# Retention's gate by tanh from PSUM, its inverse root by a guess and Newton steps on GpSimd, its norm ten steps later

## The chip, the cores and the metric

The kernel runs on the 8 cores of one Trainium2 chip, as one program without exchange between the cores: each core computes 128 of the 1024 rows of the output and reads all weights itself. The metric is the device time of the slowest core in microseconds (us).

## The reference, cut to what matters

One decoder layer. Two token mixers read one input projection: a sparse attention (16 heads, three branches) and a retention (4 heads with values 256 wide). The change touches the end of the retention only, its norm over each head and its gate:

```python
g_r = z[..., ...]                                  # 1024 columns of the projection, the gate's logits
ret = _retention(q_r, k_r, v_r)                    # (rows, 4 heads, 256)
ret = (ret - jnp.mean(ret, -1, keepdims=True)) * lax.rsqrt(jnp.var(ret, -1, keepdims=True) + EPS)
y_r = (jax.nn.silu(g_r.astype(jnp.float32)) * ret.reshape(B, S, -1)).astype(x.dtype)
m_a, m_b = jnp.split(jax.nn.sigmoid(m_logit), 2, axis=-1)
mix = (m_a * (y_a @ w_branch_a[l]) + m_b * (y_r @ w_branch_b[l])) @ w_out[l]
```

The rows are normed before the projection; the kernel projects the rows as they are and multiplies the result by the row's factor `rs_own` afterwards, so the logits are `rs_own * ps`.

## The kernel before, in words

Every engine runs its own list, written out by hand in the order in which the functions are called, and waits at semaphores. Nothing reorders it: an instruction that waits holds up all that stands behind it on its engine.

There are four stages. Stages 1 and 2 project keys, values and queries. Stage 3 is the attention, 64 steps long (`stage3_pe`, `stage3_act`, `stage3_dve`, `stage3_pool`, each a loop over `s`). Stage 4 is the mixing, the output projection and the FFN, in which weights stream in.

A step `s` of stage 3 is: PE transposes a group of probabilities into one of two PSUM banks (L1230); ACT copies it out (`probs_act`, L1302, tile `probs_T_hi`); DVE writes what is left of it (`probs_dve`, L1308, `probs_T_lo`, semaphore `pt_lo`). PE's step `s` waits for DVE's step `s - 2` (`pt_lo`, `s - 1`), since there are two banks. Every second step PE multiplies probabilities by values (`pv_pe`, L1248), and every other one it makes new scores (`scores_pe`, L1206 to L1209), for which DVE finds the maximum (L1406, L1408) and ACT the exponential (`exp_act`, L1317). Two heads, a pair, take 8 steps. After a pair DVE adds its parts (`pair_sum_dve`, L1348 and L1357, semaphore `y_sum`; PE's first product of the next pair waits for it), GpSimd adds the halves (`pair_add`, L1366, semaphore `y_T`, in its step 11, 19, ...), and ACT copies that (`pair_hi_act`, L1342, waits for `y_T`, in its step 13, 21, ...).

In the gaps of the steps PE works on fillers (`fill_pe`, the table `FILL_TO`): the projections of the retention's gate (j = 0, 1), of the merge gates (2 to 5) and branch b (6, 7). Each uses one PSUM bank, F_BANK; ACT copies it out (`fill_act`, L1338), which frees it (`fill_out`) for the next. The gate's halves are copied in ACT's steps 0 and 9.

GpSimd (POOL) makes the low halves of the fillers' weights in halves of a block (`half_split_pool`, L314), weighs the probabilities (`weigh_pool`, L1431, in its steps 3, 7, 11, ..., after DVE's `row_weight`, L1422), and copies queries (`query_pool`, L995, steps 1, 5, 9, ...).

The retention's results (`ret`, `ret_y` in the rows) are there as stage 3 begins. DVE takes their statistics in its steps 2 to 6. In ACT's step `NORM_AT` = 9, `norm_act` comes at 11 to 14, and GpSimd's product with the gate (`norm_pool`, L1114, semaphore `r_y`) in its step 13. At the end of PE's step 26 (`TURN_AT[0]`) `early_rows_pe` transposes the product (L1498); it waits for `r_y`.

Of the kernel before, what the change touches and what calls it, by code (L numbers as in the profile page):

```python
# [95 lines left out]
def layer(nc, xt_d, x_d, w_d, const_d, rope_d, pad_d, gain_d, out_d):  # L96
    with ExitStack() as ctx:
# [20 lines left out]
        aqscale = tile(ctx, "att_query_scale", [1])  # L118
# [584 lines left out]
        bn, agg, ln_ve, ln_std, ln_rs, ret_ln = (  # L703
            sem("ret_bn"), sem("ret_agg"), sem("ret_var"), sem("ret_std"), sem("ret_rstd"), sem("ret_normed"))
# [212 lines left out]
        def stage2_act(act):  # L917
# [20 lines left out]
            act.wait_ge(q_scale, 1)  # L938
# [222 lines left out]
        fill_out, r_silu, r_y = sem("fill_out"), sem("ret_silu"), sem("ret_y_done")  # L1161
# [293 lines left out]
        def stage3_dve(dve):  # L1455
            for s in range(STEPS):
                if s % 2 == 1 and s >= 3 and s - 2 + 8 <= STEPS:
# [483 lines left out]
```

## Time and profile before

| | |
|---|---|
| median of 3 runs | 506.3 us (505.11 to 506.86) |
| profiled execution, its own time | 505.94 us |
| its span, slowest core (4) | 504.1 us; the others 496.5 to 503.0 us |
| outside the span | 1.8 us |
| share of the span busy, core 4 | PE 92%, DVE 70%, ACT 62%, POOL 48% |
| stage 3 on core 4 | from about 234 to 370 us |

The rows below are of core 4. Busy PE is matmuls in flight, so its share is no measure of its speed. Times of starts are microseconds from the start of the span.

### The profile page before, as it was taken

To read this page: it belongs to the slowest core of one execution; us is meant where nothing else is said; L and a number is where in the kernel's file an instruction comes from. 1 tells how busy PE (TensorE), PEld (TensorE's weight loads), DVE (VectorE), ACT (ScalarE), POOL (GpSimd) and SP (SyncE) were. 2 spreads that over 40 slices of the span, in tenths; PEclk is the share of its full clock that TensorE was granted. 3 is DMA by queue.
4 is the path that set the end of the run, shared out by engine and by line. 5 is a ranking of instruction groups with operands and counts; after the bars stand their busy time and mean duration, and the time that the engine had idled before them with its cause. 6 is when DMAs were issued, how large, how long until landed. Compare 5 with 4: busy or idle time off the path is not lost.

```text
span 504.1 us, 6784 instructions; the slowest of 8 cores (496.5 to 504.1 us)
## 1 busy us (share of the span) xinstructions
PE 465.6 (92%) x2461; PEld 389.4 (77%) x2461; DVE 351.5 (70%) x522; ACT 310.7 (62%) x496; POOL 241.2 (48%) x223
## 2 busy tenths in 40 slices
PE   0988999999999989999979999999989699999995
PEld 0766888888887869998858888888775477888774
DVE  1658657456346978875775777677667799888784
ACT  2556343343225475777979788787775758666682
POOL 1249747446344318949496888585971300000000
PEclk9999999999999989999987999999999799999999
DMA  7966220220125599924221422444569999999971
GB/s 166 299 243 239 84 85 1 85 83 1 42 80 187 171 294 286 298 105 166 85 92 77 145 106 94 158 168 168 183 234 310 368 297 317 333 343 341 345 267 42
DMA packets 15617, 93.08 MB, mean 185 GB/s; under 512 B 2016, under 2 KB 2144, under 8 KB 6240
## 3 DMA queue, kind: packets, MB, share of 16 engines
q1 hardware_dynamic: 14400, 88.67, 52.1%
q0 software_dynamic: 1184, 3.98, 3.2%
q8 instruction: 20, 0.33, 0.3%
q14 instruction: 13, 0.11, 0.1%
HBM read 90.25 MB, written 0.52 MB: 180 GB/s over the span
## 4 chain that ended last, share of the span: by engine, by line
PE 55%; DVE 13%; DMA 12%; ACT 10%; issue 4%; POOL 3%; SPq 2%; DVEq 0%; ACTq 0%; POOLq 0%
PE ps L331 15%; PE ps L333 14%; PE ps L332 14%; DMA rope_tables<-rope 4%; DMA w_raw_ring<-weights 4%; DVE w_lo_ring L327 4%; DMA gain_rows<-gains 3%; PE ps L1248 2%; PE ps L1230 2%; ACT w_hi_ring L284 2%; DVE probs_T_lo_even L1308 2%; ACT w_hi_ring L290 2%; PE ps L1209 1%; PE ps L755 1%; DVE neg_max L1406 1%
## 5 line engine op out<-in xcount | busy, mean ns | idle before, releaser
L327 DVE TENSOR_TENSOR w_lo_ring<-w_raw_ring,w_hi_ring 128x2048 fp32r<-128x2048 f32 (+1 forms) x34 | 80.8, 2390 | 16.3 <-ACT w_hi_ring L284 16.2
L284 ACT ACTIVATE w_hi_ring<-w_raw_ring 128x2048 fp32r<-128x2048 f32 (+1 forms) x37 | 68.9, 1874 | 22.1 <-DMA w_raw_ring<-weights 22.1
L314 POOL TENSOR_TENSOR w_lo_ring<-w_raw_ring,w_hi_ring 128x1024 fp32r<-128x1024 f32 x30 | 71.3, 2390 | 0.9 <-ACT w_hi_ring L290 0.5
L331 PE MATMUL ps<-w_hi_ring,x_T_hi_odd 128*128 128x512 f32 (+2 forms) x172 | 65.6, 381 | 2.6 <-DVE w_lo_ring L327 2.6
L332 PE MATMUL ps<-w_hi_ring,x_T_lo_odd 128*128 128x512 f32 (+2 forms) x172 | 64.4, 375 | 0.0
L333 PE MATMUL ps<-w_lo_ring,x_T_hi_odd 128*128 128x512 f32 (+2 forms) x172 | 64.3, 374 | 0.0
L545 DVE SCALAR_TENSOR_TENSOR ret_state_pre<-ps,const_table,ret_state_pre 128x512 f32<-128x512 f32 x48 | 33.1, 751 | 30.2 <-PE ps L333 30.2
L331 PE MATMUL ps<-w_hi_ring,x_T_hi_even 128*128 128x512 f32 x64 | 25.6, 401 | 15.2 <-DVE w_lo_ring L561 13.3
L331 PEld LDWEIGHTS ps<-w_hi_ring,x_T_hi_odd 128*128 128x128 f32 x172 | 33.5, 195 | 8.0 <-DVE w_lo_ring L327 3.4
L1308 DVE TENSOR_TENSOR probs_T_lo_even<-ps,probs_T_hi_even 128x512 fp32r<-128x512 f32 x32 | 22.0, 686 | 24.0 <-ACT probs_T_hi_even L1302 24.0
L1431 POOL TENSOR_TENSOR probs_win_cmp<-probs_win_cmp,row_weight 128x640 f32<-128x640 f32 (+1 forms) x32 | 24.1, 776 | 29.7 <-DVE row_weight L1422 29.6
L331 PE MATMUL ps<-w_hi_ring,rows_T_hi 128*128 128x512 f32 x88 | 36.4, 414 | 1.8 <-DVE rows_T_lo L1523 1.4
L333 PEld LDWEIGHTS ps<-w_lo_ring,x_T_hi_odd 128*128 128x128 f32 x172 | 33.4, 194 | 5.8
L332 PEld LDWEIGHTS ps<-w_hi_ring,x_T_lo_odd 128*128 128x128 f32 x172 | 33.3, 194 | 4.6
L332 PE MATMUL ps<-w_hi_ring,rows_T_lo 128*128 128x512 f32 x88 | 35.1, 399 | 0.0
L333 PE MATMUL ps<-w_lo_ring,rows_T_hi 128*128 128x512 f32 x88 | 35.0, 398 | 0.0
L290 ACT ACTIVATE w_hi_ring<-w_raw_ring 128x1024 fp32r<-128x1024 f32 x30 | 31.7, 1060 | 1.9 <-DMA w_raw_ring<-weights 1.9
L1308 DVE TENSOR_TENSOR probs_T_lo_odd<-ps,probs_T_hi_odd 128x512 fp32r<-128x512 f32 (+1 forms) x32 | 17.6, 554 | 13.8 <-ACT probs_T_hi_odd L1302 13.7
L331 PEld LDWEIGHTS ps<-w_hi_ring,x_T_hi_even 128*128 128x128 f32 x64 | 12.3, 193 | 18.1 <-issue 13.3
L333 PE MATMUL ps<-w_lo_ring,x_T_hi_even 128*128 128x512 f32 x64 | 25.4, 397 | 0.0
L332 PE MATMUL ps<-w_hi_ring,x_T_lo_even 128*128 128x512 f32 x64 | 25.4, 397 | 0.0
L327 DVE TENSOR_TENSOR w_lo_last<-w_raw_last,w_hi_last 128x2048 fp32r<-128x2048 f32 x10 | 22.8, 2287 | 1.5 <-ACT w_hi_last L284 1.5
(333 smaller groups left out, 1346.8 us busy)
## 6 DMA issues: line engine op xcount, KB each, us to landing
w_raw_ring<-weights SPq DMA_DIRECT2D x51, 1024.0 KB, 7.4
w_raw_last<-weights SPq DMA_DIRECT2D x11, 1024.0 KB, 10.8
w_raw_late<-weights SPq DMA_DIRECT2D x6, 1024.0 KB, 10.6
x_rows<-x SPq DMA_DIRECT2D x8, 512.0 KB, 3.7
x_T_raw<-x_T SPq DMA_DIRECT2D x6, 512.0 KB, 4.6
w_raw_ring<-weights SPq DMA_DIRECT2D x4, 512.0 KB, 10.4
w_raw_more<-weights SPq DMA_DIRECT2D x2, 1024.0 KB, 9.4
gain_rows<-gains POOLq DMA_DIRECT2D x3, 512.0 KB, 9.1
```

The lines of the kernel that those rows point to most:

```text
L284: nc.scalar.activation(split_of(b)[0], raw_of(b), ACT.Copy).then_inc(block_hi, 1)
L290: done = nc.scalar.activation(split_of(b)[0][:, at], raw_of(b)[:, at], ACT.Copy)
L314: done = nc.gpsimd.tensor_tensor(lo[:, at], raw_of(b)[:, at], hi[:, at].bitcast(F32), ALU.subtract)
L327: nc.vector.tensor_tensor(lo, raw_of(b), hi.bitcast(F32), ALU.subtract).then_inc(block_lo, 1)
L331: nc.tensor.matmul(out, xh_, wh_, start=first, stop=False)
L332: nc.tensor.matmul(out, xl_, wh_, start=False, stop=False)
L333: return nc.tensor.matmul(out, xh_, wl_, start=False, stop=last)
L545: nc.vector.scalar_tensor_tensor(out=G[:, f, :], in0=ps[:, 5 + i % 3, :], scalar=g, in1=G[:, f, :], op0=ALU.mult, op1=ALU.add).then_inc(g_ ...
L1230: mm = nc.tensor.transpose(ps[0:w, T_BANK + s % 2, j * P:(j + 1) * P], (Ps if kind == "sel" else Pw)[:, p % 3, kb * P:kb * P + w], ident)
L1248: mm = nc.tensor.matmul(ps[:, O_BANK, at].rearrange("p (a n) -> p a n", a=2), v, part[u % 2][0:w, :, j * P:(j + 1) * P], start=g in (0, 2) ...
L1308: nc.vector.tensor_tensor(ptl[u % 2][:, s % 2, 0:w], ps[:, T_BANK + s % 2, 0:w], pth[u % 2][:, s % 2, 0:w].bitcast(F32), ALU.subtract).the ...
L1431: done = nc.gpsimd.tensor_tensor(x, x, w, ALU.mult)
```

## The change

The gate. `silu(z)` is written as `z/2 * (1 + tanh(z/2))`. ACT's copy of each half out of PSUM becomes a Tanh of PSUM with scale `rs_own/2`, and DVE (`gate_dve`, new, in its steps 0 and 9, ahead of the rest of the step) computes `(tanh + 1) * ps` from the same bank; only then is the bank free. The missing factor `rs_own/2` goes into the norm. The Silu over 1024 columns is gone.

The inverse root. ACT's Sqrt, DVE's reciprocal and DVE's last scalar_tensor_tensor are gone. DVE makes a first guess in eight instructions of one column each, in its step 6; GpSimd makes three Newton steps of four instructions on 4 columns (its steps 8, 9, 10), and folds mean and factor in with three more (step 11).

The norm. `NORM_AT` goes from 9 to 19: ACT's four `norm_act` stand in its steps 19 to 22 instead of 11 to 14, and `norm_pool` in GpSimd's step 23 instead of 13. PE's own list stays word for word the same.

```diff
@@ in stage 2: the half factors, ahead of qscale on DVE
+            for i, half in enumerate((0.5, -0.5)):
+                nc.vector.tensor_scalar(half_rs[:, i:i + 1], rs_own, half, None, ALU.mult).then_inc(q_scale, 1)
@@ norm_stats_dve
-            nc.vector.tensor_scalar(lnv[:, 0, :], mv[:, :, 1], EPS, None, ALU.add).then_inc(ln_ve, 1)
-
-        def norm_dve(dve):
-            dve.wait_ge(ln_std, 1)
-            nc.vector.reciprocal(lnv[:, 2, :], lnv[:, 1, :]).then_inc(ln_rs, 1)
-            dve.wait_ge(ln_rs, 1)
-            nc.vector.scalar_tensor_tensor(out=lnv[:, 0, :], in0=mv[:, :, 0], scalar=-1.0, in1=lnv[:, 2, :],
-                                           op0=ALU.mult, op1=ALU.mult).then_inc(ln_rs, 1)
+            for h in range(RH):
+                nc.vector.tensor_scalar(v_[:, h:h + 1], mv[:, h, 1:2], EPS, None, ALU.add).then_inc(ln_rs, 1)
+            for h in range(RH):
+                dve.wait_ge(ln_rs, RH)
+                nc.vector.tensor_scalar(r_[:, h:h + 1].bitcast(I32), v_[:, h:h + 1].bitcast(I32), -0.5, float(0x5f3759df),
+                                        ALU.mult, ALU.add).then_inc(ln_guess, 1)
+
+        def newton_pool(pool, i):
+
+            pool.wait_ge(*((ln_rs, RH + 4 * i) if i else (ln_guess, RH)))
+            nc.gpsimd.tensor_tensor(t_, r_, r_, ALU.mult).then_inc(ln_rs, 1)
+            pool.wait_ge(ln_rs, RH + 1 + 4 * i)
+            nc.gpsimd.tensor_tensor(t_, t_, v_, ALU.mult).then_inc(ln_rs, 1)
+            pool.wait_ge(ln_rs, RH + 2 + 4 * i)
+            nc.gpsimd.tensor_scalar(t_, t_, -0.5, 1.5, ALU.mult, ALU.add).then_inc(ln_rs, 1)
+            pool.wait_ge(ln_rs, RH + 3 + 4 * i)
+            nc.gpsimd.tensor_tensor(r_, r_, t_, ALU.mult).then_inc(ln_rs, 1)
+
+        def fold_pool(pool):
+
+            pool.wait_ge(ln_rs, RH + 4 * NEWTON)
+            nc.gpsimd.tensor_tensor(v_, r_, half_rs[:, 1:2].to_broadcast([P, RH]), ALU.mult).then_inc(ln_fold, 1)
+            nc.gpsimd.tensor_tensor(r_, r_, half_rs[:, 0:1].to_broadcast([P, RH]), ALU.mult).then_inc(ln_fold, 1)
+            pool.wait_ge(ln_fold, 2)
+            nc.gpsimd.tensor_tensor(v_, v_, mv[:, :, 0], ALU.mult).then_inc(ln_fold, 1)
...
-        NORM_AT, TURN_AT = FILLED_AT[1] + 1, (FILLED_AT[3] + 1, FILLED_AT[4] + 1)
+        NEWTON = 3
+        NORM_AT, TURN_AT = FILLED_AT[1] + 11, (FILLED_AT[3] + 1, FILLED_AT[4] + 1)
...
+            if FILLERS[j] == "gate":
+                nc.scalar.activation(glog[:, j * HALF:(j + 1) * HALF], ps[:, F_BANK, :], ACT.Tanh, scale=half_rs[:, 0:1]).then_inc(g_tanh, 1)
+                return
...
+        def gate_dve(dve, j):
+            at = slice(j * HALF, (j + 1) * HALF)
+            dve.wait_ge(g_tanh, j + 1)
+            nc.vector.scalar_tensor_tensor(out=glog[:, at], in0=glog[:, at], scalar=1.0, in1=ps[:, F_BANK, :],
+                                           op0=ALU.add, op1=ALU.mult).then_inc(fill_out, 1)
...
-                if s == NORM_AT:
-                    act.wait_ge(ln_ve, 1)
-                    nc.scalar.activation(lnv[:, 1, :], lnv[:, 0, :], ACT.Sqrt).then_inc(ln_std, 1)
-                    act.wait_ge(fill_out, 2)
-                    nc.scalar.activation(glog[:], glog[:], ACT.Silu).then_inc(r_silu, 1)
-                if s in range(NORM_AT + 2, NORM_AT + 2 + RH):
-                    norm_act(act, s - NORM_AT - 2)
+                if s in range(NORM_AT, NORM_AT + RH):
+                    norm_act(act, s - NORM_AT)
...
+                if s in range(4 + RH, 4 + RH + NEWTON):
+                    newton_pool(pool, s - 4 - RH)
+                if s == 4 + RH + NEWTON:
+                    fold_pool(pool)
```

On ACT, at the end of step 8 and in steps 9 to 11, there stands before (a name is what is written, `<-` what it is made from; L1338 copies the gate's second half out of PSUM, L1385 is the Sqrt and L1387 the Silu):

```order
L1338 ACTIVATE ret_gate<-ps,rstd 128x512
L1302 ACTIVATE probs_T_hi_even<-ps 128x512
L1317 ACTIVATE probs_sel,row_sum<-ps,neg_max 128x1024
L1385 ACT_TABLE_LOAD
L1385 ACTIVATE ret_ln<-ret_ln 128x4
L1387 ACT_TABLE_LOAD
L1387 ACTIVATE ret_gate<-ret_gate 128x1024
L1302 ACTIVATE probs_T_hi_odd<-ps 128x512 x2
L1317 ACT_TABLE_LOAD
L1317 ACTIVATE probs_win_cmp,row_sum<-ps,neg_max 128x640
L1317 ACTIVATE probs_win_cmp,row_sum<-ps,neg_max 128x64
L1106 ACTIVATE ret_y<-ret_y,ret_ln 128x256
```

and of the change, whose lines have other numbers (L1357 is the Tanh, L1325 and L1340 are what was L1302 and L1317):

```order
L1357 ACTIVATE ret_gate<-ps,half_rstd 128x512
L1325 ACTIVATE probs_T_hi_even<-ps 128x512
L1340 ACTIVATE probs_sel,row_sum<-ps,neg_max 128x1024
L1325 ACTIVATE probs_T_hi_odd<-ps 128x512 x2
L1340 ACTIVATE probs_win_cmp,row_sum<-ps,neg_max 128x640
L1340 ACTIVATE probs_win_cmp,row_sum<-ps,neg_max 128x64
```

Three table loads, the Sqrt and the Silu have left ACT's list here, and no load has come in with the Tanh.

On POOL, from the weighing of step 7 to that of step 11, there stands before:

```order
L1431 TENSOR_TENSOR probs_win_cmp<-probs_win_cmp,row_weight 128x64
L314 TENSOR_TENSOR w_lo_ring<-w_raw_ring,w_hi_ring 128x1024 x2
L995 CAST q_hi_one<-q_hi_lo 64x128
L1366 TENSOR_TENSOR att_y_T<-att_y_near,att_y_far 128x128
L1431 TENSOR_TENSOR probs_win_cmp<-probs_win_cmp,row_weight 128x640
```

and of the change (L315, L996 and L1398 are what was L314, L995 and L1366; the four rows of the third Newton step, which repeat those of the second, stand between the last two):

```order
L315 TENSOR_TENSOR w_lo_ring<-w_raw_ring,w_hi_ring 128x1024
L1110 TENSOR_TENSOR ret_ln<-ret_ln 128x4
L1112 TENSOR_TENSOR ret_ln<-ret_ln 128x4
L1114 TENSOR_SCALAR ret_ln<-ret_ln 128x4
L1116 TENSOR_TENSOR ret_ln<-ret_ln 128x4
L315 TENSOR_TENSOR w_lo_ring<-w_raw_ring,w_hi_ring 128x1024
L996 CAST q_hi_one<-q_hi_lo 64x128
L1110 TENSOR_TENSOR ret_ln<-ret_ln 128x4
L1112 TENSOR_TENSOR ret_ln<-ret_ln 128x4
L1114 TENSOR_SCALAR ret_ln<-ret_ln 128x4
L1116 TENSOR_TENSOR ret_ln<-ret_ln 128x4
...
L1398 TENSOR_TENSOR att_y_T<-att_y_near,att_y_far 128x128
```

Twelve small instructions have come in ahead of the pair's sum (`att_y_T`), each waiting for the one before it.

In POOL's step 23 the product with the gate (L1136) now stands between the weighing and the query's copy:

```order
L1458 TENSOR_TENSOR probs_win_cmp<-probs_win_cmp,row_weight 128x640
L1458 TENSOR_TENSOR probs_win_cmp<-probs_win_cmp,row_weight 128x64
L1136 TENSOR_TENSOR ret_y<-ret_y,ret_gate 128x1024
L996 CAST q_hi_one<-q_hi_lo 64x128
L315 TENSOR_TENSOR w_lo_ring<-w_raw_ring,w_hi_ring 128x1024
```

## Rows read from the trace of the kernel before

**Rows 1.** Stretches: length, busy us of PE, PEld, DVE, ACT, POOL, clock, DMA share, GB/s.
```profile
234.29:250.82 16.53, 16.02 (x103) 13.82 (x102) 12.30 (x31) 14.34 (x29) 8.38 (x8) 1.00 0.35 128
250.82:275.07 24.25, 19.97 (x103) 16.41 (x102) 16.09 (x35) 19.54 (x37) 19.72 (x15) 0.79 0.25 88
275.07:290.80 15.73, 15.60 (x101) 13.37 (x100) 11.59 (x31) 12.45 (x28) 13.86 (x13) 1.00 0.38 133
```

**Rows 2.** ACT in order of time (start, duration; in brackets idle before, releaser).
```profile
254.53 1.28 ACT L1385 ACT_TABLE_LOAD   x1
...
257.34 1.06 ACT L1387 ACTIVATE ret_gate<-ret_gate 128x1024 f32<-128x1024 f32 x1
...
259.39 1.28 ACT L1317 ACT_TABLE_LOAD   x1
...
264.54 0.60 ACT L1106 ACTIVATE ret_y<-ret_y,ret_ln 128x256 f32<-128x256 f32 x1 [2.67 <-DVE ret_ln L1101]
```

**Rows 3.** PE in order of time.
```profile
235.75 0.63 PE L1230 MATMUL ps<-const_table,probs_sel 128*128 128x128 f32 x4 [0.17 <-DVE probs_T_lo_even L1308]
...
259.75 0.63 PE L1230 MATMUL ps<-const_table,probs_win_cmp 128*128 128x128 f32 x4 [1.92 <-DVE probs_T_lo_odd L1308]
...
262.22 0.63 PE L332 MATMUL ps<-w_hi_ring,x_T_lo_odd 128*128 128x512 f32 x1
...
265.64 1.09 PE L1230 MATMUL ps<-const_table,probs_win_cmp 128*128 128x128 f32 x4 [2.36 <-DVE probs_T_lo_odd L1308]
```

**Rows 4.** DVE in order of time.
```profile
249.08 1.43 DVE L1095 TENSOR_SCALAR ret_ln<-ret_mean_var 128x4 f32<-128x4 f32 x1
...
255.59 0.28 DVE L1357 TENSOR_TENSOR att_y_far<-ps,att_y_parts 64x128 f32<-64x128 f32 x1
...
260.59 3.91 DVE L1101 SCALAR_TENSOR_TENSOR ret_ln<-ret_mean_var,ret_ln 128x4 f32<-128x4 f32 x1
```

**Rows 5.** POOL in order of time.
```profile
207.21 1.12 POOL L1148 CAST sel_v_hi_lo<-sel_v_rows 128x1024 fp32r<-128x1024 f32 x1
...
257.70 1.50 POOL L1431 TENSOR_TENSOR probs_win_cmp<-probs_win_cmp,row_weight 128x640 f32<-128x640 f32 x2
259.16 4.67 POOL L314 TENSOR_TENSOR w_lo_ring<-w_raw_ring,w_hi_ring 128x1024 fp32r<-128x1024 f32 x2
...
264.03 0.45 POOL L1366 TENSOR_TENSOR att_y_T<-att_y_near,att_y_far 128x128 f32<-128x128 f32 x1
```

**Rows 6.** The second pair's copy on ACT, and what PE's step 24 waits for.
```profile
287.44 0.30 ACT L1342 ACTIVATE rows_T_hi<-att_y_T 128x128 fp32r<-128x128 f32 x1
...
288.21 0.42 DVE L1308 TENSOR_TENSOR probs_T_lo_odd<-ps,probs_T_hi_odd 128x256 fp32r<-128x256 f32 x1 [0.80 <-ACT probs_T_hi_odd L1302]
...
290.16 0.60 PE L1230 MATMUL ps<-const_table,probs_sel 128*128 128x128 f32 x4
```

**Rows 7.** Gate product now (step 13), POOL's step 23, PE's step 26.
```profile
273.05 2.39 POOL L1114 TENSOR_TENSOR ret_y<-ret_y,ret_gate 128x1024 f32<-128x1024 f32 x1
...
293.85 1.51 POOL L1431 TENSOR_TENSOR probs_win_cmp<-probs_win_cmp,row_weight 128x640 f32<-128x640 f32 x2
...
296.24 0.66 PE L1498 MATMUL ps<-const_table,ret_y 128*128 128x128 f32 x4 [0.43 <-ACT merge_gates L1338]
```

**Rows 8.** Instructions by line (ns min/median/max), and two POOL groups (busy us, mean ns).
```profile
L545 DVE SCALAR_TENSOR_TENSOR ret_state_pre<-ps,const_table,ret_state_pre x48: 749/751/753, 59.1 to 159.9; 128x512 f32<-128x512 f32 x48
L1422 DVE TENSOR_SCALAR row_weight<-row_sum_inv,gates x48: 195/214/217, 226.3 to 359.3; 128x1 f32<-128x1 f32 x48
...
L1431 POOL TENSOR_TENSOR probs_win_cmp<-probs_win_cmp,row_weight 128x64 f32<-128x64 f32 x16 | 4.7, 296 | 0.0
...
L1935 POOL MEMSET const-bfloat16-1.0<- 128x1 bf16 x1 | 0.1, 96 | 0.0
```

**Rows 9.** The end: busy time of a stretch; what SP's queue waited for.
```profile
400.00:450.00 50.00, 49.36 (x212) 40.04 (x213) 46.06 (x37) 35.71 (x31) 0.00 (x0) 0.96 0.98 327
...
SPq L280 <- PE ps L333: 319.2, 60, 19.6
```

More of the change, by code:

```diff
@@ L15 @@
 FR = mybir.dt.float32r
+I32 = mybir.dt.int32
 ALU = mybir.AluOpType
@@ L117, in layer @@
         qscale = tile(ctx, "query_scale", [RH])
-        aqscale = tile(ctx, "att_query_scale", [1])
+        aqscale, half_rs = tile(ctx, "att_query_scale", [1]), tile(ctx, "half_rstd", [2])
         tot = tile(ctx, "row_stats", [16])
@@ L702, in layer @@
         in_done, im_out, o_done, o_out = sem("ret_inner_done"), sem("ret_inner_out"), sem("ret_o_done"), sem("ret_o_out")
-        bn, agg, ln_ve, ln_std, ln_rs, ret_ln = (
-            sem("ret_bn"), sem("ret_agg"), sem("ret_var"), sem("ret_std"), sem("ret_rstd"), sem("ret_normed"))
+        bn, agg, ln_guess, ln_rs, ln_fold, ret_ln = (
+            sem("ret_bn"), sem("ret_agg"), sem("ret_rstd_guess"), sem("ret_rstd_steps"), sem("ret_rstd_folded"), sem("ret_normed"))
         rs_own = rstd[:, OWN:OWN + 1]
@@ L937, in stage2_act @@
             act.wait_ge(multiplied, n_mult(B_QR + 1))
-            act.wait_ge(q_scale, 1)
+            act.wait_ge(q_scale, 3)
             for h in range(RH):
@@ L1087, in stage2_dve @@
             weights_dve(dve, 1, 1)
+        v_, t_, r_ = (lnv[:, i, :] for i in range(3))
         def norm_stats_dve(dve):
@@ L1094, in norm_stats_dve @@
             dve.wait_ge(agg, RH)
-            nc.vector.tensor_scalar(lnv[:, 0, :], mv[:, :, 1], EPS, None, ALU.add).then_inc(ln_ve, 1)
-        def norm_dve(dve):
-            dve.wait_ge(ln_std, 1)
-            nc.vector.reciprocal(lnv[:, 2, :], lnv[:, 1, :]).then_inc(ln_rs, 1)
-            dve.wait_ge(ln_rs, 1)
-            nc.vector.scalar_tensor_tensor(out=lnv[:, 0, :], in0=mv[:, :, 0], scalar=-1.0, in1=lnv[:, 2, :],
-                                           op0=ALU.mult, op1=ALU.mult).then_inc(ln_rs, 1)
+            for h in range(RH):
[19 more added lines that the diff above has]
+            nc.gpsimd.tensor_tensor(v_, v_, mv[:, :, 0], ALU.mult).then_inc(ln_fold, 1)
         def norm_act(act, h):
-            act.wait_ge(ln_rs, 2)
+            act.wait_ge(ln_fold, 3)
             nc.scalar.activation(ret[:, h, :], ret[:, h, :], ACT.Identity, bias=lnv[:, 0, h:h + 1],
@@ L1111, in norm_pool @@
             pool.wait_ge(ret_ln, RH)
-            pool.wait_ge(r_silu, 1)
+            pool.wait_ge(fill_out, 2)
             flat = ret[:].rearrange("p h e -> p (h e)")
@@ L1160, in layer @@
         g_exp, g_one, g_inv, g_ok = sem("gate_exp"), sem("gate_one"), sem("gate_sigmoid"), sem("gate_valid")
-        fill_out, r_silu, r_y = sem("fill_out"), sem("ret_silu"), sem("ret_y_done")
+        fill_out, g_tanh, r_y = sem("fill_out"), sem("ret_gate_tanh"), sem("ret_y_done")
         q_zero, q_one = sem("q_zeros_set"), sem("q_ones_set")
@@ L1335, in fill_act @@
             else:
-                dst, scale = (glog if FILLERS[j] == "gate" else mlog)[:], rs_own
+                dst, scale = mlog[:], rs_own
             at = j - FILLERS.index(FILLERS[j])
             nc.scalar.activation(dst[:, at * HALF:(at + 1) * HALF], ps[:, F_BANK, :], ACT.Copy, scale=scale).then_inc(fill_out, 1)
+        def gate_dve(dve, j):
[3 more added lines that the diff above has]
+                                           op0=ALU.add, op1=ALU.mult).then_inc(fill_out, 1)
         def pair_hi_act(act, pair):
@@ L1456, in stage3_dve @@
             for s in range(STEPS):
+                for j in range(FILLERS.count("gate")):
+                    if s - 1 == FILLED_AT[j]:
+                        gate_dve(dve, j)
                 if s % 2 == 1 and s >= 3 and s - 2 + 8 <= STEPS:
@@ L1473, in stage3_dve @@
                     norm_stats_dve(dve)
-                if s == NORM_AT + 1:
-                    norm_dve(dve)
             pair_sum_dve(dve, HEADS // 2 - 1)
```

## The prediction

> **What bounds the kernel now.** I read the busy time by stretch first, cut at the starts of ACT's steps 0, 8, 16 and 24, so that each stretch is one pair of heads. PE is in flight for nearly the whole of the first and the third (16.02 of 16.53 us, 15.60 of 15.73), while DVE and ACT have room: there PE's list sets the pace. The second takes 24.25 us, with PE in flight for 19.97 of them and a granted clock of 0.79 [rows 1]. It holds the same 103 matmuls as the first. That is the place of the change, and 24.25 - 16.53 = 7.7 us is what something costs there.
>
> What it is, the engines in order of time say. ACT loads a table, does the Sqrt, loads another, does the Silu over 1024 columns (1.06 us), comes back to two steps of attention and loads the exponential's table again; a load takes 1.28 us, and there are three [rows 2]. PE meanwhile waits 1.92 us for DVE's `probs_T_lo`, which waits for ACT's copy [rows 3]. Then DVE's scalar_tensor_tensor on 4 columns takes 3.91 us [rows 4], ACT waits 2.67 us for it [rows 2], and PE 2.36 us, for the `probs_T_lo` that stands behind it on DVE [rows 3]. After the first wait PE's matmuls of 512 columns take 0.63 us, at the lower level, 1.2 GHz.
>
> On the 3.91 us: it ends when POOL's run of products from 259.16 to 264.48 does [rows 4, 5], and it reads two tensors from SBUF. DVE's scalar_tensor_tensor with one operand in PSUM takes 749 to 753 ns in all of 48 cases [rows 8]. The Trainium skill (Advanced Engine Details and Errata, GPSIMD Details) says that GpSimd shares an interface with DVE, in conflict with DVE instructions that have two SBUF inputs or run in a two-port mode; the rows agree. By that rule the new gate instruction, with one tensor in SBUF and one in PSUM, costs the 0.75 us that the rows give and not another 3.9.
>
> After stage 3 the weights' stream takes over: DMA share 0.98, with PE in flight as well. But SP's queue has waited 319.2 us in total for PE to free the ring's slots [rows 9], so the stream starts when stage 3 lets it. I take a gain in stage 3 to reach the end whole.
>
> **The change part by part,** in microseconds at the end of stage 3 on core 4, the slowest.
>
> *Removed: -7.7.* Sqrt, Silu, three table loads and the two DVE instructions at their place. The list of ACT shows no load with the Tanh. The direct removals on ACT are 3 x 1.28 + 1.06 and a wait of 2.67, together 7.6 [rows 2]; the excess of the stretch is 7.7 [rows 1]. Both ways agree, and I take the stretch. At the least, if only PE's two waits go and the low clock stays, it is 4.3.
>
> *Tanh for Copy: 0.* Same columns, same bank, a scale pointer in both.
>
> *gate_dve in step 0: +0.2.* One instruction of 0.75 [rows 8] between ACT's copy and the freeing of the bank. DVE is idle while ACT makes the copies, so most is covered, but PE's step 2 waits for DVE's step 0 with 0.17 us of idleness already [rows 3]. Between 0 and 0.75; near the lower end, as the idleness ahead of it is larger than the work.
>
> *gate_dve in step 9: +0.7.* Here DVE is busy without a pause up to the pair's sum, whose last part ends at 255.87 [rows 4], and PE's first product of the next pair waits for that. What DVE does ahead of it comes out on PE. From 0 to 0.75.
>
> *DVE's step 6: 0.* Eight instructions of one column for one that took 1.43 behind a POOL product [rows 4]. One-column instructions took at most 217 ns, in 48 cases all over stage 3 [rows 8]: at most 1.7 for eight. The two for the half factors in stage 2 are the same, at most 0.4; I take nothing, as they stand among DVE's longer work.
>
> *Newton steps on POOL: +1.5.* Here the order counts. Twelve instructions, each waiting for the one before, come in ahead of the first pair's `pair_add`, and ACT waits for that sum in its step 13. Before, it ended at 264.48 [rows 5], and ACT, held up by the stall, came later than that. Without the stall ACT comes early: the second pair's copy stands 287.44 - 275.07 = 12.4 us after the start of its stretch [rows 6, 1], so the first is wanted at 250.82 + 0.2 + 0.7 + 12.4 = 264.1. POOL doesn't get earlier, since it has a backlog at this place: it runs from 257.70 on without a pause, 4.67 of it on weights [rows 5]. No row has 4 columns on POOL. The bounds are the memset of one column, 0.10, and the product of 64 columns, 0.30 [rows 8]; with the semaphore between them I take 0.2, so 12 x 0.2 = 2.4. The sum comes at 264.48 + 0.2 + 2.4 = 267.1, and ACT waits 3.0 us. PE has some spare: in the next pair the `probs_T_lo` that its step 24 needs is there at 288.63, and it starts at 290.16 [rows 6], 1.5 later. So PE loses 3.0 - 1.5 = 1.5. With 0.10 it is 0.3; with 0.30 it is 2.7, and 1.0 more if ACT, at 12.45 of 15.73 us in a normal stretch [rows 1], catches up slowly. The three folding instructions in step 11 stand behind the weighing and hold up only weights that are wanted steps later: 0.
>
> *The norm on ACT in steps 19 to 22: +0.3.* Four activations of 0.60 [rows 2], 2.4 at most, in a stretch with 15.73 - 12.45 = 3.3 us free [rows 1]. Mostly covered.
>
> *The product with the gate in POOL's step 23: +1.5.* In step 13 it had steps to spare. Now it stands behind the weighing, which starts only when DVE's `row_weight` of its step 25 is there: 293.85, and ends at 295.36. Adding 2.39 gives 297.75, in the time of before. PE wants the product in its step 26, at 296.24 [rows 7]. Both times move together with the rest of the stage, so PE waits 1.5 us longer than its present 0.43. No cover: PE's list is the pace there. At the least 0, if PE itself is late.
>
> *Sum:* -7.7 + 0.2 + 0.7 + 1.5 + 0.3 + 1.5 = -3.5. Against the profiled execution's 505.9 that is 502.4. The median of the runs is 0.4 higher, so 502.8 in its terms.
>
> **The rivals.**
>
> *The whole stall comes back as time* (nothing of it is lost elsewhere). For it: PE's list is unchanged and the additions are small. Against it: the two waits above follow from the order on POOL. 506.3 - 7.5 = 498.8.
>
> *A first use on POOL, slower than before.* POOL has not yet done a tensor_scalar in this kernel. If its first one cost 6 us more, the pair's sum would come at 273, ACT would wait 9, PE 7.5 in place of 1.5: -3.5 + 6 = +2.5, so 508.8. It decides from about 3.5 us extra on. Against it: the first Cast on POOL took 1.12 us for 1024 columns [rows 5]. For it: no row shows this instruction. The Trainium skill (GPSIMD Engine Reference, section 2.1) speaks of some 6 us without a visible instruction at the first call of a freshly loaded kernel; for built-in operations the Cast's row shows none.
>
> *Clock.* The two new waits are each of the length after which PE fell to the lower level [rows 3]. The stall's stretch had 19.97 us in flight for matmuls that took 16.02 at the full clock [rows 1], 3.95 us for the low level. If the new waits bring all of that back, -3.5 + 3.95 = +0.4: 506.7, no change.
>
> *The tail takes it.* If the stream of weights were bound by its own rate since before the end of stage 3, the end would not move: 506.3. Against it is the long waiting of SP's queue for PE [rows 9].
>
> **How the numbers follow.** Forecast, 2 to 6 us gained: 0.58. Whole gain: 0.15. Clock or tail takes it: 0.14. Slower by POOL: 0.07, and by the upper ends of all the terms together, 0.06. A measurement of this kernel tells a change from none at about 0.3%, 1.5 us. So faster 0.75, the same 0.12, slower 0.13. The forecast's own range is 500.3 to 504.8. The range with the whole gain below and the lost gain above is 499.0 to 506.6.
>
> **What the changed profile would show.** Right: the stretch from ACT's step 8 to 16 at about 18 to 19 us, no table load in it, a granted clock near 1; DVE with no instruction over 1.3 us there; POOL's Newton instructions at 0.1 to 0.3 us; ACT's copy L1374 in step 13 waiting about 3 us for POOL's `att_y_T`; PE waiting 1.5 us or more ahead of the transposes of `ret_y`, for POOL's L1136. Wrong: a Newton instruction of microseconds, `gate_dve` at far more than 0.75, a stage 4 that is longer by what stage 3 lost, or neither of the two waits.

## The result: 3.6 us slower

The changed kernel took 509.4 us (median of 6 runs, 508.7 to 511.1), the kernel before 506.1 us (6 runs beside it). The ratio is 1.0072, 95% interval 1.0054 to 1.0090: slower by 0.5 to 0.9%, and 0.72% of 506 us is 3.6 us. The forecast was 502.8 us, and its range with the rivals ended at 506.6. The medians here and below are of all runs and the ratios of the fast ones alone, without those in which the cores of one die had a lower clock, so that a ratio can differ a little from the quotient of its medians, and f3_newton_later, with one fast run, has none.

The stretches first, cut at the starts of ACT's steps 0, 8, 16, 24 and 32, on core 4 as in [rows 1] (length, then busy us of PE, PEld, DVE, ACT, POOL, clock, DMA share, GB/s):

```profile
231.99:248.61 16.62, 15.98 (x103) 13.80 (x102) 12.49 (x39) 14.32 (x29) 7.43 (x8) 1.00 0.36 127
248.61:269.60 20.99, 18.09 (x114) 15.24 (x112) 12.25 (x32) 12.53 (x29) 20.08 (x28) 1.00 0.28 102
269.60:286.08 16.48, 14.84 (x95) 12.47 (x94) 11.58 (x31) 14.11 (x33) 14.24 (x15) 1.00 0.36 127
286.08:305.87 19.79, 17.06 (x102) 15.09 (x102) 12.28 (x32) 13.95 (x32) 17.27 (x15) 0.91 0.28 99
```

The second stretch is 3.3 us shorter than the 24.25 of [rows 1], with POOL busy for 20.08 of its 20.99 us. The third is 0.75 longer. The fourth takes 19.79; before it took 16.88:

```profile
290.80:307.68 16.88, 16.45 (x107) 14.32 (x106) 12.19 (x32) 13.86 (x30) 14.33 (x15) 1.00 0.33 114
```

On ACT no table load stands in the second stretch any more (start, duration, idle before, releaser). One long wait does, and PE's wait follows from it:

```profile
261.39 0.19 ACT L1340 ACTIVATION_READ_ACCUMULATOR probs_sel<-ps,neg_max 128x1 f32 x1
265.47 0.31 ACT L1374 ACTIVATE rows_T_hi<-att_y_T 128x128 fp32r<-128x128 f32 x1 [3.89 <-POOL att_y_T L1398]
```

```profile
266.82 0.63 PE L1253 MATMUL ps<-const_table,probs_sel 128*128 128x128 f32 x4 [2.44 <-DVE probs_T_lo_odd L1331]
```

POOL in the same time, on core 4, up to the sum that ACT waits for:

```profile
256.96 2.40 POOL L315 TENSOR_TENSOR w_lo_ring<-w_raw_ring,w_hi_ring 128x1024 fp32r<-128x1024 f32 x1
259.32 0.19 POOL L1110 TENSOR_TENSOR ret_ln<-ret_ln 128x4 f32<-128x4 f32 x1
259.59 0.20 POOL L1112 TENSOR_TENSOR ret_ln<-ret_ln 128x4 f32<-128x4 f32 x1
259.89 0.18 POOL L1114 TENSOR_SCALAR ret_ln<-ret_ln 128x4 f32<-128x4 f32 x1
...
260.31 2.38 POOL L315 TENSOR_TENSOR w_lo_ring<-w_raw_ring,w_hi_ring 128x1024 fp32r<-128x1024 f32 x1
262.64 0.28 POOL L996 CAST q_hi_one<-q_hi_lo 64x128 fp32r<-64x128 f32 x1
262.89 0.19 POOL L1110 TENSOR_TENSOR ret_ln<-ret_ln 128x4 f32<-128x4 f32 x1
...
264.84 0.20 POOL L1116 TENSOR_TENSOR ret_ln<-ret_ln 128x4 f32<-128x4 f32 x1
264.99 0.45 POOL L1398 TENSOR_TENSOR att_y_T<-att_y_near,att_y_far 128x128 f32<-128x128 f32 x1
```

A Newton instruction takes 0.18 to 0.20 us, and the next Newton instruction starts 0.27 to 0.30 us after it. The first four fill the time from 259.32 to 260.31 and the other eight that from 262.89 to 264.99: twelve are 3.1 us. POOL has no other pause here. The counterpart of [rows 7], core 4, on POOL and on PE:

```profile
290.58 2.34 POOL L1136 TENSOR_TENSOR ret_y<-ret_y,ret_gate 128x1024 f32<-128x1024 f32 x1
```

```profile
293.06 1.08 PE L1530 MATMUL ps<-const_table,ret_y 128*128 128x128 f32 x4 [2.73 <-POOL ret_y L1136]
```

Stage 3, from ACT's step 0 to its step 63, takes 135.0 us in the mean of the eight cores, 133.6 before: a loss of 1.4 where 3.5 were to be won. And there is a second loss, ahead of the change. Stage 3 begins at 233.9 us in the mean of the cores; before it began at 231.5. Not one instruction of stage 1 differs. But PE's products there do, by duration. Two groups before, core 0, from 60 to 150 us (count, busy us, mean ns, idle):

```profile
L333 PE MATMUL ps<-w_lo_ring,x_T_hi_odd 128*128 128x512 f32 x48 | 18.7, 389 | 0.0
L333 PE MATMUL ps<-ret_k_lo,x_rows_hi 128*128 128x512 f32 x35 | 13.6, 389 | 0.0
```

and after:

```profile
L334 PE MATMUL ps<-w_lo_ring,x_T_hi_odd 128*128 128x512 f32 x48 | 19.0, 396 | 0.0
L334 PE MATMUL ps<-ret_k_lo,x_rows_hi 128*128 128x512 f32 x33 | 12.8, 389 | 0.0
```

All six groups that multiply `x_T` with 512 columns of the ring went from 389 to 396 ns; the groups of `ret_k` with `x_rows` didn't move. The clock is 1.00 in both. Such a product starts before the one ahead of it ends, so the distance from one start to the next is what counts for the time: it went from 227 to 234 ns as well (median of core 0, between 50 and 150 us). There are 468 such products in the trace ahead of stage 3, so 7 ns each is up to 3.3 us, enough for the 2.4.

One thing had moved for them. The new tile `half_rstd`, of two columns, takes 32 bytes per partition in the program's allocations and stands ahead of `row_stats`. Every tile behind it starts 32 bytes higher (`x_T_hi_odd` at 105120 in place of 105088), while the ring, ahead of it, stays (`w_hi_ring` at 49280). A second set of weight slots, `w_hi_more` and `w_lo_more`, lies behind `x_T_hi_odd` and moved with it. Its twelve products of 512 columns kept their time; here four of them after the change, core 0:

```profile
L334 PE MATMUL ps<-w_lo_more,x_T_hi_odd 128*128 128x512 f32 x4 | 1.6, 389 | 0.0
```

### The profile page after: what moved, and what is told of

It reads as the page before. It is cut to its first block, busy times and chain, and to the rows that moved or that the text cites. A ratio compares the mean times of both kernels' runs of the same rounds, so it can differ in the third digit from the quotient of the medians.

```text
span 507.5 us, 6803 instructions; the slowest of 8 cores (500.6 to 507.5 us)
## 1 busy us (share of the span) xinstructions
PE 467.1 (92%) x2461; PEld 388.4 (77%) x2461; DVE 346.8 (68%) x531; ACT 305.2 (60%) x491; POOL 244.4 (48%) x238
## 4 chain that ended last, share of the span: by engine, by line
PE 54%; DMA 13%; DVE 12%; POOL 9%; ACT 6%; issue 3%; SPq 2%; DVEq 0%; ACTq 0%; POOLq 0%
PE ps L332 15%; PE ps L334 14%; PE ps L333 14%; DMA w_raw_ring<-weights 5%; DMA rope_tables<-rope 4%; POOL w_lo_ring L315 4%; DMA gain_rows<-gains 3%; DVE w_lo_ring L328 3%; PE ps L1253 2%; PE ps L1271 2%; ACT w_hi_ring L285 1%; PE ps L756 1%; PE ps L1232 1%; DVE probs_T_lo_even L1331 1%; POOL probs_win_cmp L1458 1%
## 5 line engine op out<-in xcount | busy, mean ns | idle before, releaser
L328 DVE TENSOR_TENSOR w_lo_ring<-w_raw_ring,w_hi_ring 128x2048 fp32r<-128x2048 f32 (+1 forms) x34 | 79.2, 2344 | 16.1 <-ACT w_hi_ring L285 16.0
L315 POOL TENSOR_TENSOR w_lo_ring<-w_raw_ring,w_hi_ring 128x1024 fp32r<-128x1024 f32 x30 | 71.3, 2388 | 1.8 <-ACT w_hi_ring L291 1.7
L332 PEld LDWEIGHTS ps<-w_hi_ring,x_T_hi_even 128*128 128x128 f32 x64 | 12.4, 194 | 17.9 <-issue 13.1
```

The costliest lines, as they stand in the source:

```text
L315: done = nc.gpsimd.tensor_tensor(lo[:, at], raw_of(b)[:, at], hi[:, at].bitcast(F32), ALU.subtract)
L328: nc.vector.tensor_tensor(lo, raw_of(b), hi.bitcast(F32), ALU.subtract).then_inc(block_lo, 1)
L332: nc.tensor.matmul(out, xh_, wh_, start=first, stop=False)
```

## First experiments: where the tiles lie, and the Newton steps ahead of the weighing

**e1_pad.** In the kernel before:

```
-        aqscale = tile(ctx, "att_query_scale", [1])
+        aqscale, unused = tile(ctx, "att_query_scale", [1]), tile(ctx, "unused", [2])
```

> The kernel before with one more tile of two columns that nothing reads, at the place where the changed kernel has half_rstd. The program's allocations then put row_stats and every tile behind it 32 bytes per partition further up, as in the changed kernel; the weight ring and the table of constants, which lie ahead, stay. Theory P (place): the 512-column products of x_T with blocks of the ring took 389 ns each before and 396 ns after, while those of ret_k with x_rows stayed at 389 to 391 ns, so the loss ahead of stage 3 is one of addresses. This kernel then shows 396 ns there, stage 3 starting about 2.4 us later (233.9 against 231.5 us), and 508.3 to 508.9 us in all. Rival R (the code): the loss comes with the changed kernel's own instructions or their places in the instruction memory; this kernel then shows 389 ns and 506.1 us.

Measured: 508.3 us against 505.7, ratio 1.0044 (1.0025 to 1.0064). Stage 3 starts at 233.7 us. Core 0, 60 to 150 us:

```profile
L333 PE MATMUL ps<-w_lo_ring,x_T_hi_odd 128*128 128x512 f32 x44 | 17.4, 396 | 0.0
L333 PE MATMUL ps<-ret_k_lo,x_rows_hi 128*128 128x512 f32 x38 | 14.8, 389 | 0.0
```

Theory P holds, rival R doesn't. Eight unused bytes per partition cost the kernel before 0.44%.

**e2_aligned.** In the changed kernel:

```
-        ... tile(ctx, "half_rstd", [2])
+        ... tile(ctx, "half_rstd", [16])
```

> The changed kernel with half_rstd of 16 columns (64 bytes) in place of 2: every tile behind it starts at a multiple of 64 bytes again, as before the change. Nothing else differs. Theory P: 389 ns for the products of x_T with the ring, stage 3 starting at 231.5 us, and about 2.4 us less than the changed kernel: 506.5 to 507.3 us, which is what stage 3's own sum of about +0.5 us leaves. Rival R: no difference from the changed kernel, 509.4 us.

Measured: 509.3 us against 505.7, ratio 1.0072 (1.0044 to 1.0100); the time that theory P gave was missed, and rival R's 509.4 was met for another reason. The row says why:

```profile
L334 PE MATMUL ps<-w_lo_ring,x_T_hi_odd 128*128 128x512 f32 x43 | 16.9, 394 | 0.0
```

A multiple of 64 bytes is not what counts: with a shift of 64 the products take 394 ns.

**e3_pad_ahead.** In the kernel before, the unused tile ahead of the ring:

```
+        unused = tile(ctx, "unused", [2])
         slots = weight_slots(ctx, "ring", 4)
```

> The kernel before with the same unused two columns ahead of the weight ring, so that the ring, the constants and all else lie 32 bytes further up together. Theory P in its first form (what counts is how the two operands of a product lie to one another, since ret_k and x_rows moved together and kept their 389 ns): 389 ns for x_T with the ring, and 506.1 us. Theory P in its second form (what counts is that an operand doesn't start at a multiple of 64 bytes): 396 ns or more for x_T with the ring, and 508.5 us or more.

Measured: 506.1 us against 505.7, ratio 1.0003 (0.9984 to 1.0022), stage 3 starting at 231.6 us.

```profile
L334 PE MATMUL ps<-w_lo_ring,x_T_hi_odd 128*128 128x512 f32 x47 | 18.3, 389 | 0.0
```

Here `x_T` lies where it lay in e1_pad, 32 bytes higher, and is fast, because the ring lies 32 bytes higher too. The first form of theory P holds: it is the distance between such a product's two operands that counts. It fits that `ret_k` and `x_rows`, and `x_T_hi_odd` and the slots `more`, which moved together in every kernel, never changed.

**e4_newton_early.** From e2_aligned, on POOL:

```
-                if s in range(4 + RH, 4 + RH + NEWTON):
-                    newton_pool(pool, s - 4 - RH)
-                if s == 4 + RH + NEWTON:
-                    fold_pool(pool)
+                if s == 2 + RH:
+                    for i in range(NEWTON):
+                        newton_pool(pool, i)
+                    fold_pool(pool)
```

> As e2_aligned, and the twelve Newton instructions and the three folds issued in POOL's step 6 in place of steps 8 to 11, so ahead of the weighing of step 7, for which POOL waits anyway, and no longer between it and pair_add. Theory N (the Newton stretch is what ACT waits for): ACT's wait for POOL's att_y_T of 3.9 us goes to under 1 us, stage 3 gains 1 to 2 us, and the time is 1 to 2 us under e2_aligned: about 505.2 us. Rival M: PE is behind at that place anyway by the work of the stretch, and the time is that of e2_aligned within 0.3 us.

Measured: 509.7 us, ratio 1.0080 (1.0055 to 1.0105), as e2_aligned within the interval, and in the trace a little worse: the stretch from step 8 takes 21.76 us in the mean of the cores, against 20.92. Neither number of theory N was met; rival M's was, roughly (0.4 us off where it gave 0.3). ACT and PE on core 4:

```profile
266.87 0.31 ACT L1374 ACTIVATE rows_T_hi<-att_y_T 128x128 fp32r<-128x128 f32 x1 [2.84 <-POOL att_y_T L1398]
```

```profile
261.58 0.72 PE L1253 MATMUL ps<-const_table,probs_win_cmp 128*128 128x128 f32 x4 [2.59 <-POOL probs_win_cmp L1458]
```

There was no time at this place in which POOL "waits anyway": it works from 245 to 273 us without a pause. The fifteen instructions now hold up the weighing of step 7 as well, for which PE waits 2.59 us, and then `pair_add`, so that ACT's copy comes 17.66 us into the stretch, and not 16.86 as in the changed kernel. Each instruction ahead of `pair_add` delays it, wherever it stands. POOL's own work is the bound of this stretch.

## Second experiments: no tile moved, and the two waits one by one

All four keep the two numbers in a tile that was there:

```
-        aqscale, half_rs = tile(ctx, "att_query_scale", [1]), tile(ctx, "half_rstd", [2])
+        aq = tile(ctx, "att_query_scale", [3])
+        aqscale, half_rs = aq[:, 0:1], aq[:, 1:3]
```

**f1_no_shift** has that edit alone.

> The changed kernel with its two numbers kept in columns 1 and 2 of the tile att_query_scale, which takes 32 bytes per partition for its one column anyway. No tile lies elsewhere than before the change. Two theories after e1_pad to e3_pad_ahead. P2 (what counts is how far x_T lies from the weight ring: 389 ns where neither or both had moved, 396 ns at 32 bytes, 394 ns at 64): 389 ns, stage 3 starting at 231.5 us, and 506.7 to 507.3 us. Rival R2 (part of the loss ahead of stage 3 is the code's, since e2_aligned took as long as the changed kernel): 389 ns, and still 508 us or more.

Measured: 506.4 us against 505.8, ratio 1.0016 (1.0000 to 1.0033).

```profile
L335 PE MATMUL ps<-w_lo_ring,x_T_hi_odd 128*128 128x512 f32 x45 | 17.5, 389 | 0.0
```

Theory P2 holds, rival R2 doesn't. Stage 3 starts at 231.4 us and takes 135.1, as in the changed kernel. So 1.0072 - 1.0016 = 0.56%, or 2.8 us (give or take 1.2, by the two intervals), of the result came from where tiles lie. What is left, 0.16%, can't be told from no change.

**f2_product_ahead** also has `NORM_AT = FILLED_AT[1] + 10` in place of `+ 11`.

> As f1_no_shift, and the norm one step earlier (ACT steps 18 to 21, gate product in POOL's step 22), so that the product stands ahead of the weighing of step 23, not behind it. Theory G: PE's wait for ret_y in step 26 (2.7 us in the changed kernel) goes to under 0.5 us, the weighing, put off by 2 us, has slack, and the time is 1.5 to 2.5 us under f1_no_shift. Rival: the weighing's delay makes PE wait for probs_win_cmp in its place, and the time stays.

Measured: 504.8 us, ratio 0.9978 (0.9963 to 0.9993). The stretch from step 24 goes from 19.6 to 16.70 us in the mean, which is what it was before the change (16.88). POOL's product with the weighing behind it, and PE's row, core 4:

```profile
286.77 2.40 POOL L1137 TENSOR_TENSOR ret_y<-ret_y,ret_gate 128x1024 f32<-128x1024 f32 x1
289.11 1.53 POOL L1459 TENSOR_TENSOR probs_win_cmp<-probs_win_cmp,row_weight 128x640 f32<-128x640 f32 x2
```

```profile
289.42 0.65 PE L1531 MATMUL ps<-const_table,ret_y 128*128 128x128 f32 x4 [1.00 <-ACT merge_gates L1365]
```

PE no longer waits for POOL there, but 1.00 us for ACT's copy of the merge gates. Theory G holds on the time; its "under 0.5 us" missed what is late next.

**f3_newton_later**, from f1_no_shift:

```
-                if s in range(4 + RH, 4 + RH + NEWTON):
-                    newton_pool(pool, s - 4 - RH)
-                if s == 4 + RH + NEWTON:
+                if s in range(12, 12 + NEWTON):
+                    newton_pool(pool, s - 12)
+                if s == 12 + NEWTON:
                     fold_pool(pool)
```

> As f1_no_shift, and the Newton steps in POOL's steps 12 to 14, the folds in step 15: behind pair_add and the weighing of step 11. In e4_newton_early POOL was busy without a break from 245 to 273 us, so that the twelve instructions (0.28 us from one to the next, 3.3 us in all) held up pair_add from any place ahead of it. Theory N2: with pair_add ahead of them ACT's wait for att_y_T (3.9 us in the changed kernel) goes under 1 us and stage 3 gains 0.8 to 2 us on f1_no_shift. Rival M2: the halves of blocks that POOL splits behind pair_add are late in its place and PE waits for them: no gain.

Measured: one time, 505.9 us, with the trace; what the move is worth is read from the stretches. The stretch from step 8 takes 17.9 us on every core, 3.1 less than in f1_no_shift, and ACT's wait is 0.83 us:

```profile
264.38 0.31 ACT L1375 ACTIVATE rows_T_hi<-att_y_T 128x128 fp32r<-128x128 f32 x1 [0.83 <-POOL att_y_T L1399]
```

Theory N2 holds, with more than it expected: stage 3 takes 132.5 us, 2.6 less than in f1_no_shift. The stretch from step 24 is instructive here, since its cores differ. Core 0, then core 4:

```profile
285.88:304.21 18.33, 15.31 (x101) 13.45 (x101) 12.29 (x32) 13.85 (x31) 17.10 (x17) 1.00 0.27 83
```

```profile
285.27:306.34 21.07, 18.04 (x101) 15.99 (x100) 12.47 (x32) 14.18 (x32) 17.96 (x17) 0.84 0.27 91
```

The work is the same and so is PE's wait for `ret_y` (3.02 and 3.04 us); on core 4 the granted clock fell behind it. Over the 24 cores of the changed kernel, f1_no_shift and f3_newton_later the stretch takes 18.3 us on six cores with a clock of 1.00, 19.6 to 19.9 on fourteen with 0.91, and 21.1 on four with 0.84. So, against the 16.9 of before, the wait for `ret_y` costs 18.3 - 16.9 = 1.4 us by itself, 2.9 with the clock at 0.91 and 4.2 at 0.84.

**f4_both** has both moves.

> As f1_no_shift with both moves, of f2_product_ahead and f3_newton_later. If G and N2 hold and add: 2.3 to 4.5 us under f1_no_shift, 502.5 to 504.7 us, and faster than the kernel before by 1.5 to 3.5 us. If only one holds, 505 to 506 us.

Measured: 503.6 us against 505.8, ratio 0.9947 (0.9932 to 0.9963): faster than the kernel before by 0.4 to 0.7%. The two gains add, less a new wait in ACT's step 18, since the folds are now late for the norm (core 4; stretch from step 16: 18.46 us in the mean, not 16.5):

```profile
271.32 0.60 ACT L1129 ACTIVATE ret_y<-ret_y,ret_ln 128x256 f32<-128x256 f32 x1 [3.55 <-POOL ret_ln L1125]
```

## Third experiments: the best order, one part alone, and the period

**g1_all_moved**, from f3_newton_later; the later call in the step is dropped:

```
                 if s % 4 == 3 and s + 6 < STEPS:
+                    if s == NORM_AT + RH:
+                        norm_pool(pool)
                     weigh_pool(pool, next_part(s - 1)[0])
```

> As f3_newton_later (no tile shifted, Newton in POOL's steps 12 to 14, folds in step 15, norm in ACT's steps 19 to 22), and in POOL's step 23 the gate product stands ahead of the weighing. In f4_both ACT waited 3.53 us at the first norm, put at step 18, for the folds (stretch from step 16 to 24: 18.46 us); with the norm at step 19 f3_newton_later had 16.74 us there. Theory: the stretches are 17.9, 16.7 and 16.7 us from steps 8, 16 and 24, stage 3 takes 129.3 us, and the time is 1.3 to 2 us under f4_both, so 501.5 to 502.3 us and about 4 us under the kernel before. Rival: with ACT further ahead the folds are as late against it as in f4_both; the stretch from 16 stays at 18 us or more, and the time at 503.5 us.

Measured: 503.3 us against 507.9 on this chip, ratio 0.9916 (0.9899 to 0.9933): 4.3 us faster than before the change. The 501.5 to 502.3 us of the theory were missed, since the kernel before takes 2 us more on this chip; against f4_both the ratio fell by 0.0031, or 1.6 us, which is within the 1.3 to 2 that it gave. It held in its lengths (core 4):

```profile
246.02:263.91 17.89, 17.41 (x110) 14.80 (x108) 12.26 (x32) 12.52 (x29) 17.63 (x17) 1.00 0.36 119
263.91:280.64 16.73, 15.59 (x100) 13.16 (x99) 11.60 (x31) 14.21 (x33) 16.15 (x24) 1.00 0.38 126
280.64:297.54 16.90, 15.29 (x101) 13.43 (x101) 12.19 (x32) 13.96 (x32) 16.90 (x17) 1.00 0.35 111
```

**h1_gate_alone.** The kernel before with the gate's part alone; its core:

```
-                    act.wait_ge(fill_out, 2)
-                    nc.scalar.activation(glog[:], glog[:], ACT.Silu).then_inc(r_silu, 1)
...
             nc.vector.reciprocal(lnv[:, 2, :], lnv[:, 1, :]).then_inc(ln_rs, 1)
             dve.wait_ge(ln_rs, 1)
+            nc.vector.tensor_scalar(lnv[:, 2, :], lnv[:, 2, :], half_rs[:, 0:1], None, ALU.mult).then_inc(ln_rs, 1)
+            dve.wait_ge(ln_rs, 2)
```

> The kernel before with the gate's part of the change alone: Tanh in the fills, gate_dve on VectorE, the halved scale folded in by one more small instruction of norm_dve; Sqrt, the reciprocal and the norm stay where they were (ACT step 9 and steps 11 to 14), no tile is shifted. Theory B (a stall by busy time): Silu's 1.06 us and one of the table loads of 1.28 us leave ACT, gate_dve adds 0.7 us, and the stretch from step 8 to 16 goes from 23.56 to about 21.9 us; 504.2 us. Rival S (Sqrt's two loads, in and back out, make the stall by themselves, since the waits behind them hide the rest): the stretch stays over 23 us, and the time at 506 us.

Measured: 508.9 us against 507.9, ratio 1.0022 (1.0007 to 1.0036). The stretch from step 8 takes 23.9 us in the mean, no less than before (23.56). Two table loads are left and the Silu is gone, and nothing was won: theory B missed by 2 us. Rival S gave the right number but not the right reason. DVE and POOL, core 1, whose stretch starts at 250.8 us like that of core 4 in [rows 1], so that the times can be compared:

```profile
258.21 6.27 DVE L1103 TENSOR_SCALAR ret_ln<-ret_ln,att_query_scale 128x4 f32<-128x4 f32 x1
264.51 0.16 DVE L1105 SCALAR_TENSOR_TENSOR ret_ln<-ret_mean_var,ret_ln 128x4 f32<-128x4 f32 x1
```

```profile
257.68 1.50 POOL L1442 TENSOR_TENSOR probs_win_cmp<-probs_win_cmp,row_weight 128x640 f32<-128x640 f32 x2
259.14 4.66 POOL L315 TENSOR_TENSOR w_lo_ring<-w_raw_ring,w_hi_ring 128x1024 fp32r<-128x1024 f32 x2
263.75 0.28 POOL L996 CAST q_hi_one<-q_hi_lo 64x128 fp32r<-64x128 f32 x1
264.00 0.45 POOL L1379 TENSOR_TENSOR att_y_T<-att_y_near,att_y_far 128x128 f32<-128x128 f32 x1
```

DVE's instruction on 4 columns starts 2.4 us earlier than the one of [rows 4] and takes 2.4 us longer. It ends at 264.48, and POOL's unbroken run ends at 264.45; in the kernel before they ended at 264.50 and 264.48 [rows 4, 5]. The stall ended when POOL paused, whatever ACT did. So it is on seven of the eight cores before the change and on six here, to 0.03 us; on the other three DVE came free within 0.4 us of the end of POOL's run. The Trainium skill (Advanced Engine Details and Errata, GPSIMD Details) says that GpSimd shares an interface with DVE, in conflict with DVE instructions that have two SBUF inputs or run in a two-port mode; the trace agrees, here with 6.27 us for 4 columns. The instruction reads one tensor and a pointer, and which of the two conditions it met no run shows. That a held instruction waits for the whole run isn't a rule, though: the tensor_scalar of 1.43 us in [rows 4] ended at 250.51, as one of POOL's products ended and the next began. And no run takes away the two DVE instructions alone, so what the table loads would cost without them is open.

**p128_pad and p256_pad.** As e1_pad with 32 and with 64 unused columns.

> The kernel before with an unused tile of 32 columns (128 bytes) where e1_pad has 2. It asks for the period of the effect of place. If distances count by 128 bytes: 389 ns for x_T with the ring and no loss. If the period is longer: a mean between 389 and 396 ns or above, and 1 to 2.5 us of loss.

> The same with 64 columns (256 bytes), one look, for the duration of the products of x_T with the ring alone: 389 ns if the period is 256 bytes or a part of it, else 390 to 396 ns.

Measured: p128_pad 510.1 us against 507.9, ratio 1.0040 (1.0024 to 1.0055). p256_pad ran once, for the duration of the products; its 509.4 us against 507.9 don't show that the time comes back too. The same group in both, core 0, 60 to 150 us:

```profile
L333 PE MATMUL ps<-w_lo_ring,x_T_hi_odd 128*128 128x512 f32 x48 | 19.0, 395 | 0.0
```

```profile
L333 PE MATMUL ps<-w_lo_ring,x_T_hi_odd 128*128 128x512 f32 x48 | 18.7, 389 | 0.0
```

Shifts of 32, 64 and 128 bytes give 396, 394 and 395 ns, one of 256 gives 389 again. Before the change `x_T_hi_odd` lay 105088 - 49280 = 55808 bytes from the ring, 218 times 256.

Products of 256 columns don't follow this. From about 180 to 220 us of the span `x_T_hi_odd` is multiplied with 256 columns of the ring at a time, and there the shift of 32 bytes cost nothing. Before and after the change, core 0:

```profile
L333 PE MATMUL ps<-w_lo_ring,x_T_hi_odd 128*128 128x256 f32 x32 | 9.0, 282 | 0.0
L334 PE MATMUL ps<-w_lo_ring,x_T_hi_odd 128*128 128x256 f32 x32 | 9.0, 281 | 0.0
```

From one start to the next they even went from 120 to 117 ns. Why the length of the product matters is open.

## Why the prediction was wrong

Two steps failed. The Newton steps were priced with a cover of 1.5 us on PE, and there was none: they cost 3.1 us, not 1.5. And where tiles lie had no term at all: it cost 2.4 us ahead of stage 3. Beside these, the stall was put down to the wrong cause and gave back 5.7 us in the mean of the cores, not 7.0, and the gate product cost 2.7 us in the mean, not 1.5, as the clock fell behind its wait on most cores. The rival of a slow first use on POOL gave 508.8 us, close to the result, but by luck: nothing of it happened.

The mean stretches of the eight cores, in us:

| from step | 0 | 8 | 16 | 24 | stage 3 |
|---|---|---|---|---|---|
| before | 16.53 | 23.56 | 15.73 | 16.88 | 133.6 |
| changed | 16.65 | 20.97 | 16.49 | 19.58 | 135.0 |
| f1_no_shift | 16.64 | 20.98 | 16.49 | 19.61 | 135.1 |
| f2_product_ahead | 16.71 | 20.91 | 16.49 | 16.70 | 132.1 |
| f3_newton_later | 16.63 | 17.90 | 16.74 | 19.77 | 132.5 |
| f4_both | 16.63 | 17.90 | 18.46 | 16.70 | 131.0 |
| g1_all_moved | 16.63 | 17.90 | 16.73 | 16.89 | 129.7 |

*Removed, -7.7, with gate_dve's +0.7 in step 9: the cause missed, the size near.* With the Newton steps out of the way the stretch is 17.9 us, 6.3 under core 4's 24.25 where 7.0 was worked out. But core 4 was one of the two cores with the longest stall; over all eight it is 5.7. The prediction put the stall down to the loads, the Silu and the waits behind them, because 7.6 us of them equalled the excess. h1_gate_alone took away Silu and a load and won nothing: POOL's run set the end, and the prediction itself had noted that the 3.91 us end with it. That the two numbers were equal proved nothing.

*Newton steps, +1.5: measured 3.1* (f1 to f3). The duration of 0.2 was right. The step to the next is 0.28, so the sum comes 3.1 us later, not 2.4; ACT waited 3.9 us, not 3.0. The term that failed is the cover: "PE has some spare", 1.5 us, read from the copy that PE's step 24 needs. None showed: with the Newton steps moved, 3.1 us of ACT's wait went, and the stretch became 3.1 us shorter.

*Norm on ACT, +0.3: measured 0.76.* The stretch of step 16 grew so, with 3.3 us nominally free on ACT. ACT is first late at its step 20 (0.5 us), right behind the first `norm_act`, and h1_gate_alone, whose norm stayed at steps 11 to 14, keeps 15.72; no run moves back the norm alone.

*Gate product, +1.5: measured 1.4 to 4.2, 2.7 in the mean.* The delay itself was worked out well: PE's transposes of `ret_y` start 6.99 us into the stretch, before 5.44, so 1.55 later (the wait shows 2.73, as PE now gets there earlier). Six cores of the 24 paid 1.4. On the others the clock fell as well, which is the clock rival, here at one of the two waits and not at the other: where POOL is the bound (the stretch of step 8) the cores with 0.92 took 21.0 us like those with 1.00.

*Tanh and DVE's step 6, 0; gate_dve in step 0, +0.2:* the first stretch grew by 0.12, and `gate_dve` takes 0.68 us. Right. POOL's first tensor_scalar took 0.18 us with no pause around it, so the rival of a slow first use is out.

*Carry to the end, whole: right, as far as the intervals tell.* From step 63 to the end the cores took 134.6 us in the mean before and 134.7 in f1_no_shift. What g1_all_moved won in stage 3 against before, 3.9 us, arrives as 4.3, and what f4_both won against f1_no_shift, 4.2, as 3.5. Of the 3.0 us of f2_product_ahead 1.9 arrive, give or take 1.1.

*What had no term: +2.4 ahead of stage 3,* 2.8 us in the time of the whole. The prediction read the diff for instructions and gave the new tile of two columns no thought.

In sum -5.7 + 0.1 + 3.1 + 0.8 + 2.7 is +1.0 over the four stretches. The steps from 32 on took another 0.4, which no run explains, and that makes the measured 1.4; 2.4 more ahead of the stage are 3.8, near the 3.6 of the result. Without the shift the gain of 3.5 us would still have failed to appear: f1_no_shift is at no change.

## What to carry to other kernels

Before costing a diff, compare the tiles' addresses, not only the instructions: a new small tile can be kept from moving others, behind all of them or in a spare corner of one that exists, as f1_no_shift did. When an engine runs without a pause up to the instruction that others wait for, every instruction put ahead of it costs its full spacing, and a stall on another engine may end only when that one pauses, whatever else is taken out of it; a sum that equals the stall doesn't prove its cause. A wait's price has two levels, with and without the clock falling behind it, so read it on all cores.

## What the runs showed of the hardware

- A product of 512 columns whose two operands lie a multiple of 256 bytes apart took 389 ns; with 32, 64 or 128 bytes added to the distance it took 396, 394 and 395 ns, at full clock. Moving both by 32 left 389. That it goes by 256 bytes in general rests on these five placements. Products of 256 columns were not slower with 32 bytes added (281 ns, before 282).
- Dependent instructions of 4 columns on POOL took 0.18 to 0.20 us each, with 0.28 us from one start to the next.
- DVE instructions of 4 columns from SBUF took 3.91 and 6.27 us beside POOL's run. One column at a time wasn't held: in DVE's step 6, with POOL at work in both kernels, one tensor_scalar of 4 columns took 1.43 us before [rows 4], and the four of one column that replaced it 0.34 us together, core 4:

```profile
246.87 0.34 DVE L1101 TENSOR_SCALAR ret_ln<-ret_mean_var 128x1 f32<-128x1 f32 x4
```
